# Prompt attention heads: softmax factors of two heads in one go on the vector engine, products with the probabilities on the scalar engine

**Profile.** The page is one execution under the profiler, slowest core; times in us unless marked ns, Lnnn a source line. Parts: engine busy times, 40 slices in busy tenths (PEclk is TensorE's granted clock), DMA queues, the critical chain, the costliest instruction groups (busy, mean ns, idle before and its releaser), DMA issues.

```text
span 3340.0 us, 56753 instructions
## 1 busy us (share of the span) xinstructions
PE 3157.9 (95%) x22022; PEld 2839.9 (85%) x22022; DVE 1822.6 (55%) x2434; ACT 1203.7 (36%) x1485; POOL 351.7 (11%) x676
## 2 busy tenths in 40 slices
PE   7999998779999999999999999987899999999998
PEld 5776776569999999999967767765799999999998
DVE  6886565635444444444478855566354444444444
ACT  3112553424333333333331135534243333333333
POOL 3002233310000000000030023343100000000000
PEclk9999998989999999999999999988899999999999
DMA  6346366754444444444244364577444444444433
GB/s 228 147 161 239 107 215 215 251 189 151 177 153 174 153 173 155 169 153 171 106 171 172 135 237 139 189 239 253 164 169 153 174 154 173 155 172 151 176 151 129
DMA packets 142956, 579.77 MB, mean 174 GB/s; under 512 B 22113, under 2 KB 91618, under 8 KB 117058
## 3 DMA queue, kind: packets, MB, share of 16 engines
q1 hardware_dynamic: 107298, 472.78, 38.3%
q0 software_dynamic: 26688, 77.46, 6.8%
q10 hardware_dynamic: 8800, 27.40, 2.1%
HBM read 570.02 MB, written 24.18 MB: 178 GB/s over the span
## 4 chain that ended last, share of the span: by engine, by line
PE 39%; DVE 5%; DVEq 1%; issue 1%; DMA 1%; ACT 1%; PEld 1%; ACTq 1%; SPq 0%; PEldq 0%
PE banks L1180 27%; PE banks L959 4%; PE banks L760 3%; DVE arena L418 2%; PE banks L733 1%; DVE weights_lo L1563 1%; PE banks L777 0%; PEld banks L1180 0%; PE banks L993 0%; DMA arena<-in_cache_slc_k 0%; ACTq L1481 0%; DVE consts L418 0%; PE banks L891 0%; DVEq L457 0%; PEld banks L1130 0%
## 5 line engine op out<-in xcount | busy, mean ns | idle before, releaser
L1180 PE MATMUL banks<-normed_hi,weights_hi 128*128 128x288 f32 x4224 | 1250.9, 296 | 6.5 <-DVE ffn_hidden L1563 3.4
L1180 PE MATMUL banks<-normed_lo,weights_hi 128*128 128x288 f32 x4224 | 1246.1, 295 | 0.0
L1180 PE MATMUL banks<-normed_hi,weights_lo 128*128 128x288 f32 x4224 | 1241.9, 294 | 0.0
L1563 DVE TENSOR_TENSOR weights_lo<-weight_slots,weights_hi 128x2048 fp32r<-128x2048 f32 x294 | 682.0, 2320 | 970.4 <-ACTq L1481 968.9
L1478 ACT ACTIVATE weights_hi<-weight_slots 128x2048 fp32r<-128x2048 f32 x292 | 559.1, 1915 | 1063.6 <-PE banks L1180 1053.5
L1180 PEld LDWEIGHTS banks<-normed_hi,weights_hi 128*128 128x128 f32 x4224 | 791.3, 187 | 8.6 <-issue 4.8
L1180 PEld LDWEIGHTS banks<-normed_hi,weights_lo 128*128 128x128 f32 x4224 | 795.6, 188 | 0.0
L1180 PEld LDWEIGHTS banks<-normed_lo,weights_hi 128*128 128x128 f32 x4224 | 792.8, 188 | 0.0
L760 PE MATMUL banks<-normed,weight_slots 128*128 128x288 f32 x1664 | 415.3, 408 | 0.0
L760 PEld LDWEIGHTS banks<-normed,weight_slots 128*128 128x128 f32 x1664 | 312.4, 190 | 97.2 <-issue 14.6
L959 PE MATMUL banks<-conv_high,conv_weights 128*128 128x508 f32 x1024 | 332.5, 406 | 15.1 <-DVE conv_low_b L1563 10.1
(11 more groups left out here) (338 smaller groups left out, 2852.9 us busy)
## 6 DMA issues: line engine op xcount, KB each, us to landing
weight_slots<-in_w_gu SPq DMA_DIRECT2D x88, 2048.0 KB, 7.5
weight_slots<-in_w_down SPq DMA_DIRECT2D x44, 2048.0 KB, 7.5
weight_slots<-in_w_in SPq DMA_DIRECT2D x26, 2048.0 KB, 8.8
arena<-in_cache_cmp SPq DMA_DIRECT2D x256, 128.0 KB, 4.1
arena<-in_cache_cmp POOLq DMA_DIRECT2D x256, 128.0 KB, 4.2
weight_slots<-in_w_out SPq DMA_DIRECT2D x16, 2048.0 KB, 7.8
out_win_kept<-in_win_rows ACTq DMA_DIRECT2D x32, 508.0 KB, 7.4
weight_slots<-in_w_glu SPq DMA_DIRECT2D x8, 1024.0 KB, 5.9
```

Source lines behind the costliest of these rows:

```text
L1180: mm = pe.matmul(out, wt[:, hf, col], x[:, rhs + c, :], start=begin and c == 0 and i == 0, stop=(hf == 1 if end is None else end) and c == ...
L1563: return dve.tensor_tensor(out, a, b, op)
```

**Old kernel.**

| what | value |
|---|---|
| median of three runs | 3338.75 us (3329.35 to 3339.88) |
| span of the profiled execution | 3340.0 us |
| matmuls (PE) busy | 3157.9 us, 95% |
| vector engine (DVE) busy | 1822.6 us, 55% |
| scalar engine (ACT) busy | 1203.7 us, 36% |

**Computes.**

```python
def masked_softmax(s, valid):
    s = jnp.where(valid, s.astype(jnp.float32), -jnp.inf)
    m = jnp.max(s, axis=-1, keepdims=True)
    ...
    e = jnp.exp(s - m)
    den = jnp.sum(e, axis=-1, keepdims=True)
    return e / jnp.maximum(den, jnp.finfo(jnp.float32).tiny)
...
    attn = gates[..., 0:1] * o_cmp + gates[..., 1:2] * o_slc + gates[..., 2:3] * o_win
```

**Change tried.** The factors of two heads are made by one set of small instructions on the vector engine (`prompt_factor`). The six products of a head with its probabilities are made by the scalar engine, as copies with a scale for each partition (`prompt_scale` there). Also, the first weights of the compression are now counted on the semaphore of the parameters; that semaphore (`w1_in`) goes.

```diff
+                def prompt_scale(n, h):          # scalar engine
+
+                    act.wait_ge(S["p_factor"], n // 2 + 1)
+                    for c, v in enumerate([h.p1[:, 0], h.p1[:, 1], h.p0[:, 0], h.p0[:, 1], h.pc[:, 0], h.pc[:, 1]]):
+                        act.activation(v, v, ACT.Copy, scale=h.d[:, c:c + 1])
+                    act.drain().then_inc(S["p_ready"], 1)
...
                 for i in range(3):
+                    for j, h in enumerate(HEADS):
+                        prompt_scale(2 * i + j, h)
                     for j, h in enumerate(HEADS):
                         turned(2 * i + j, h)
                     for j, h in enumerate(HEADS):
                         prompt_exp(2 * i + 2 + j, h)
                 act.wait_ge(S["sw_max"], 1)
                 sample_exp(1, SW)
+                for j, h in enumerate(HEADS):
+                    prompt_scale(6 + j, h)
                 sample_exp(0, SS)
...
-                def prompt_scale(n, h):          # vector engine
-                    dve.wait_ge(S["p_exp"], n + 1)
-                    f = h.d
+                def prompt_factor(n):
+
+                    dve.wait_ge(S["p_exp"], n + 2)
+                    f = SM[:, 0:32].rearrange("p (j x) -> p j x", j=2)[:, :, 8:14]
+                    gates_ = GR[:, 0:2, 3 * n:3 * n + 6].rearrange("p t (j c) -> p t j c", j=2)
                     dve.tensor_scalar(f, f, TINY, None, ALU.max)
                     dve.drain()
                     dve.reciprocal(f, f)
                     dve.drain()
-                    tt(f[:, 0:2], f[:, 0:2], GR[:, 1, bass.ds(3 * n + 1, 2)], ALU.mult)
-                    tt(f[:, 2:4], f[:, 2:4], GR[:, 0, bass.ds(3 * n + 1, 2)], ALU.mult)
-                    tt(f[:, 4:6], f[:, 4:6], GR[:, 0:2, bass.ds(3 * n, 1)].rearrange("p t a -> p (t a)"), ALU.mult)
-                    dve.drain()
-                    for c, (v, w) in enumerate(((h.p1, 256), (h.p0, 128), (h.pc, NCMP_P))):
-                        tt(v, v, f[:, 2 * c:2 * c + 2].unsqueeze(2).to_broadcast([P, 2, w]), ALU.mult)
-                    dve.drain().then_inc(S["p_ready"], 1)
+                    tt(f[:, :, 0:2], f[:, :, 0:2], gates_[:, 1, :, 1:3], ALU.mult)
+                    tt(f[:, :, 2:4], f[:, :, 2:4], gates_[:, 0, :, 1:3], ALU.mult)
+                    for t in range(2):
+                        tt(f[:, :, 4 + t], f[:, :, 4 + t], gates_[:, t, :, 0], ALU.mult)
+                    dve.drain().then_inc(S["p_factor"], 1)
...
                 for i in range(3):
-                    prompt_scale(2 * i, a)
-                    prompt_scale(2 * i + 1, b_)
+                    prompt_factor(2 * i)
                     keys_out(i + 1, 0)
...
-                prompt_scale(6, a)
-                prompt_scale(7, b_)
+                prompt_factor(6)
```

More of the change, by code:

```diff
@@ L95 @@
 qk_sq qk_stat qk_var qk_root qk_normed kv_out vt_done vr_ready
-w1_in w1_more0 w1_more1 w1_more2 w1_more3 w1_hi w1_lo raw0_full raw1_full raw0_more raw1_more raw_used conv_hi conv_lo conv_taps
+w1_more0 w1_more1 w1_more2 w1_more3 w1_hi w1_lo raw0_full raw1_full raw0_more raw1_more raw_used conv_hi conv_lo conv_taps
 prompt_conv prompt_kept prompt_folded hid_ready w2_done ck_evac cv_evac tables_back
 ckn_sq ckn_stat ckn_var ckn_root ck_normed
-ps_done ps_max p_exp p_ready pt_done pt_evac po_done po_evac
+ps_done ps_max p_exp p_factor p_ready pt_done pt_evac po_done po_evac
 spread_ready qpad_ready cs_done c_max c_exp c_prob gsum_done tie_in ranked mask_done qpad_zero
@@ L536, in _ @@
                     sp.dma_start(WR[:, hf, 8:16, :].rearrange("p a b -> p (a b)"),
-                                 row("cmp_w1", lay * 2)[:, 2048 * hf:2048 * hf + 2048]).then_inc(S["w1_in"], 16)
+                                 row("cmp_w1", lay * 2)[:, 2048 * hf:2048 * hf + 2048]).then_inc(S["params_in"], 16)
                 sp.wait_ge(S["scan_done"], 4)
@@ L647, in _ @@
                     pool.tensor_tensor(ML[:, c, :], HC[:, c, :], MH[:, c, :].bitcast(F32), ALU.subtract).then_inc(S["x_lo"], 1)
-                for n, v in [("params_in", 32), ("ssm_in", 16), ("ssm_q0", 64), ("ssm_q1", 64), ("gate_w_in", 16), ("w2_in", 16), ("states_out", 16),
-                             ("kv_out", 16), ("tie_in", 16), ("w1_in", 32), ("tables_back", 16)] \
+                for n, v in [("params_in", 64), ("ssm_in", 16), ("ssm_q0", 64), ("ssm_q1", 64), ("gate_w_in", 16), ("w2_in", 16), ("states_out", 16),
+                             ("kv_out", 16), ("tie_in", 16), ("tables_back", 16)] \
                         + [(f"w1_more{q}", 32) for q in range(4)] \
@@ L883, in _ @@
                        for hf in range(2)] for k in range(2)]
-                pe.wait_ge(S["w1_in"], 32)
+                pe.wait_ge(S["params_in"], 64)
                 for k in (1, 0):
@@ L1356, in split_w1 @@
                     if q < 4:
-                        act.wait_ge(S["w1_in"], 32)
+                        act.wait_ge(S["params_in"], 64)
                         act.wait_ge(S["prompt_conv"], 1)
```

**Forecast.** The vector engine was taken to bound the loop, the scalar engine the stretch behind it. Per layer, 3.4 us gained against 3.2 us lost made minus 0.4 us over two layers: 3338 us predicted, range 3328 to 3346 us.

**Outcome.** Run time stayed within half a per cent, up by 0.30%.

The changed kernel takes 3346.85 us (median of 20 runs, 3337.80 to 3358.62) against 3337.15 us for the kernel before, timed beside it (20 runs, 3329.16 to 3341.24). The ratio is 1.0030, with a 95% interval from 1.0022 to 1.0037: 7 to 12 us slower. The profiled execution took 3338.48 us, with a span of 3336.8 us. It was one of the fastest of the twenty, so its span says nothing of the change; its stages do.

What follows compares the result with a forecast made beforehand.

Steps and rivals of the forecast that it cites:

- 6.8 us of gain from the loop: Head loop, both layers: two passes of each layer gain 1.7 us each, 3.4 us a layer.
- the price of a product: Scalar engine: six scaled copies of one head estimated at 1.6 us, 3.2 us a pair, against 2.54 us for six exponentials.
- the first pass of the loop: Head loop, first pass: it waits for keys and scores anyway, so only two passes of each layer gain.
- What bounds the loop: Head loop: the vector engine sets the pace, 15.2 us a pass, and about 3.3 us a pass leave it.
- That the products behind the loop come back whole: After the last pass, between the sample rows' exponentials: the scalar engine is the path, so 3.2 us a pair return whole.
- the ring of the pass: Head loop: factors, products, copies and exponentials follow in a ring, where the vector engine waits for the turns; about 13.5 us.
- The forecast of 13.5 us: Head loop: the length expected of one pass after the change, 1.7 us less than before.
- The prediction's 3.2 against 3.4: Each layer: 3.2 us lost behind the loop against 3.4 us gained in it; two layers make minus 0.4 us.
- Its way to slower: Products at 2.5 us a head: no loop gain, each layer's end 5 us longer, 3349 us; slower by over 0.3%: chance 0.10.

**Why the prediction was wrong.**

**Main cause of the outcome.** The kernel became 9.7 us slower, and 7.9 us of that are the last pair's products: they stand on the scalar engine behind the loop, where that engine is the path, and cost 3.97 us in each of two layers. With these products alone moved, and all else as before, the kernel took 1.0027 of the time before (interval 1.0017 to 1.0037); with these alone moved back, 1.0003 (0.9994 to 1.0012). The whole change gives 1.0030, the two parts together. The forecast had 6.8 us of gain from the loop to set against the loss; the second of these runs, which has the loop as changed, shows 2 us faster to 4 us slower, so that gain did not come. Two steps of the prediction failed, the price of a product and the first pass of the loop.

**What bounds the loop: right.** The prediction said that the vector engine sets the pace of the loop, 15.2 us a pass, and that 3.3 us would leave it. Factors went from 4.35 us with products to 1.12 us without, 3.2 us less, and passes two and three went to 14.27 and 14.19 us.

**That the products behind the loop come back whole: right as a mechanism.** The prediction placed them between the two sets of sample exponentials, on the path, and they are there, without idle time on either side.

**The price of a product: wrong, and it counts twice.** The prediction put six products of a head at 1.6 us, down from the 2.54 us of six exponentials with the reads of their sums. They take 1.98 us (3.97 us a pair). The rows of the kernel before already held this price. A read and the exponential behind it, in the timeline of the scalar engine:

```profile
599.09 0.18 ACT L1427 ACTIVATION_READ_ACCUMULATOR weight_slots<-weight_slots,smalls 128x1 f32 x1
599.18 0.49 ACT L1427 ACTIVATE weight_slots<-weight_slots,smalls 128x256 f32<-128x256 f32 x1
```

A read holds up the next start by 0.09 us, so six of them are worth about 0.56 us, and 2.54 us less 0.56 us make 1.98 us, an estimate from these rows that meets the measured price. By form, in the kernel after (busy us, mean ns of one), products are L1443 and exponentials L1427:

```profile
L1427 ACT ACTIVATE weight_slots<-weight_slots,smalls 128x256 f32<-128x256 f32 x32 | 16.0, 500 | 50.9 <-DVE smalls L1905 49.7
...
L1443 ACT ACTIVATE weight_slots<-weight_slots,smalls 128x256 f32<-128x256 f32 x32 | 14.5, 500 | 9.7 <-DVEq L1920 8.7
...
L1427 ACT ACTIVATE weight_slots<-weight_slots,smalls 128x128 f32<-128x128 f32 x32 | 12.3, 386 | 0.0
...
L1443 ACT ACTIVATE weight_slots<-weight_slots,smalls 128x128 f32<-128x128 f32 x32 | 10.8, 386 | 0.0
...
L1427 ACT ACTIVATE weight_slots<-weight_slots,smalls 128x15 f32<-128x15 f32 x32 | 9.3, 292 | 0.0
...
L1443 ACT ACTIVATE weight_slots<-weight_slots,smalls 128x15 f32<-128x15 f32 x32 | 7.8, 292 | 0.0
```

A scaled copy takes exactly what an exponential of its size takes, 500, 386 and 292 ns, and only the reads go. From 15 to 256 columns the time grows by 208 ns only, so more than half of each instruction does not grow with the data. The Trainium skill, "ScalarE: Activation LUTs", section "What ACT_TABLE_LOAD costs", states the same rule: about 280 ns and 0.833 ns a column with one pointer operand, whatever the function, and about 93 ns of overlap between neighbours. These rows agree: its rule makes 493 ns of 256 columns, where 500 were measured, and the twelve products of a pair, whose durations add up to 4.7 us, took 3.88 us.

The extra 0.77 us a pair (3.97 in place of 3.2) lies on the ring of the pass too. In the second pass the twelve products run from 587.88 to 591.85; then come the copies of the first head, which release the turns of the second head, whose bias the vector engine starts at 594.31:

```profile
593.14 0.30 PE L1028 MATMUL banks<-consts,weight_slots 128*128 128x128 f32 x1 [0.34 <-ACTq L1437]
```

The forecast of 13.5 us and 0.77 us make the measured 14.27 us. So passes two and three gained 1.0 us each, 1.9 us a layer, where 3.4 us were forecast, and the layer's end lost 4.0 us, where 3.2 us were forecast.

**That the first pass loses nothing: wrong.** The prediction let the first pass wait for keys and scores in any case, and so put its loss at nothing. From the second head's maxima ahead of the loop to the first ones in it, the first layer of the kernel before takes 11.47 us. There the matmul engine waits 1.53 and 1.73 us for keys, and it makes the next heads' scores in part at a granted clock of 0.50, which is the lower of its two levels (573.12 to 576.26). In its second layer the same scores have a clock of 1.00, and the stretch takes 9.50 us. With the products on the scalar engine it took 11.40 us or more in all six layers traced, since the work now stands in a row. The rows are of three engines in the kernel after, second layer, where the second head's maxima start at 2227.23:

```profile
2229.94 0.17 DVE L1912 TENSOR_SCALAR smalls<-smalls 128x12 f32<-128x12 f32 x1 [1.28 <-ACTq L1428]
...
2230.93 3.87 ACT L1443 ACTIVATE weight_slots<-weight_slots,smalls 128x256 f32<-128x256 f32 x12 [1.05 <-DVEq L1920]
...
2234.88 0.33 PE L1028 MATMUL banks<-consts,weight_slots 128*128 128x128 f32 x1 [0.49 <-ACTq L1444]
```

The factors wait for both heads' exponentials, the products for the factors, and the first turn for all twelve products (in the first pass the code lets it wait for both heads): 7.65 us from the maxima to that turn. In the kernel before, the vector engine works on the first head while the scalar engine makes the second head's exponentials, and the turn comes after 5.74 us (2233.31 to 2239.05). The difference, 1.9 us, comes off a layer's gain where the keys come in time. From the second maxima ahead of the loop to the last ones in it, the traces give 44.0 us a layer with the vector engine's products in all passes (four layers, 42.8 to 44.7) and 43.1 us with the scalar engine's (six layers, 42.7 to 44.4): 0.9 us gained on average, not 3.4. The shortest layer of each kind, 42.82 and 42.74 us, shows next to no gain.

**The sum.** With the measured price alone, the prediction's own sum would have given 1.9 us of gain and 4.0 us of loss a layer, 4 us slower in all. With the first pass in it as well, minus 0.9 and plus 3.97 are 3.1 us a layer, 6.1 us in all, and the transposes behind the longer pause add a little (below): 0.5 us a layer, so 7 us against measured 7 to 12. The prediction's 3.2 against 3.4 had both terms wrong in the same direction. Its way to slower, a loop that gains nothing and an end longer by 5 us a layer, was nearly the case, with 4 us in place of 5. It was given too small a chance for a sum that was a difference of two estimates.

**The semaphore.** Merging the compression weights' semaphore with that of the parameters does not carry the loss: without it, with the last pair alone moved, the loss was there, and with it in place and the last pair undone the kernel took 1.0003. No trace of either kernel has a wait ahead of the first matmul of the compression, where the merged semaphore is waited for. A wait of 0.7 to 2.3 us for other weights, a quarter of the way through these matmuls, stands in seven of eight layers traced with the merged semaphore and in one of four without; whether the semaphore has a part in it, and so a small cost of its own, was not measured.

**What to carry to other kernels.**

Work that moves to an idler engine has to be priced in every stretch in which it runs: here the vector engine was the limit in the loop and the scalar engine behind it, and one pair of four decided the time. The Trainium skill, "Perfetto Trace Analysis", section "Optimizing Scalar/DVE Operations", says that offloading to the scalar engine may make sense where the vector engine is saturated. In the loop, where it was busy for 13.55 of 15.24 us, the trace agrees: passes two and three became 1.0 us shorter. But busy time alone did not tell where the move pays: behind the loop, before the change, the vector engine was busy for 7.86 of 9.55 us and the scalar engine for 7.04, and yet the move cost its whole price there, because the matmul engine's last wait, 3.67 us, ended with the scalar engine's copies. So look at which engine ends the last wait. Price a scalar copy by a row of the same form with the same kinds of operands, even if its function is another one. Look at the first pass of a loop by itself, since its engines overlap in another way than in the later passes. And where the forecast is a small difference of two estimates, say how wide each of them is.

**What the runs showed of the hardware.**

After the pause behind the loop the matmul engine gets its full clock back sooner in some runs and later in others. From the first transposes to the first values, first layer (the columns are length, busy times of PE, PEld, DVE, ACT and POOL, granted clock, DMA share and GB/s); before:

```profile
632.04:643.57 11.53, 10.57 (x68) 8.79 (x67) 6.57 (x12) 4.49 (x9) 0.31 (x1) 0.90 0.23 72
```

and the change when it was run again:

```profile
637.52:649.96 12.44, 11.49 (x67) 9.69 (x67) 4.95 (x9) 4.48 (x9) 0.30 (x1) 0.83 0.20 67
```

The same matmuls take 0.9 us longer, at a mean granted clock of 0.83 instead of 0.90: more of them ran at 1.2 GHz, the lower of the two levels, before the clock rose to 2.4 GHz. All of it lies in the first transposes (3.57 and 4.48 us); what follows takes 7.96 us in both. It is not in every trace, and that the longer pause is its cause is not shown: over six layers with the last pair on the scalar engine this stretch took 11.4 to 12.4 us (mean 12.0), over six without 10.9 to 12.2 (mean 11.5). Followed on to the output projection, it took 74.1 to 76.3 us (mean 75.4) with the last pair on the scalar engine and 72.7 to 75.0 us (mean 73.9) without. With these 1.5 us a layer in place of 0.5 the sum above would be about 9 us, but six layers of each kind are few for so small a difference.

The mean granted clock of a whole run was 0.9767 over the 20 runs of the change, 0.9781 with the last pair alone moved, 0.9790 with it undone and 0.9792 for 25 runs of the kernel before. It does not point at the last pair alone: with passes two and three on the scalar engine and the last pair undone it was 0.9782, against 0.9795 for 15 runs of the kernel before. And 7.9 us more at 0.50, the clock of the pause, lower the mean of a run by 0.001 by themselves, an estimate from the stretch of 9.55 and 13.52 us in the profile after. Whether the clock accounts for the last 2 to 3 us between the traces' sum and the median stays open.
